# SyncE asks for every weight block as soon as its slot is free, without a cap of four blocks under way

**Trace summary.** The page is one execution under the profiler, slowest core; times in us unless marked ns, Lnnn a source line. Parts: engine busy times, 40 slices in busy tenths (PEclk is TensorE's granted clock), DMA queues, the critical chain, the costliest instruction groups (busy, mean ns, idle before and its releaser), DMA issues.

```text
span 273.0 us, 7600 instructions; the slowest of 8 cores (266.3 to 273.0 us)
## 1 busy us (share of the span) xinstructions
PE 242.9 (89%) x3225; PEld 189.5 (69%) x3225; DVE 175.1 (64%) x368; ACT 111.4 (41%) x173; POOL 41.5 (15%) x21
## 2 busy tenths in 40 slices
PE   8899999998899999999998699888999778993670
PEld 3788888787778888778886433677877667883450
DVE  1529922588879879787787802755566764753845
ACT  3537221034663573553357300342444433433720
POOL 0749943300033006003000000000000000000000
PEclk9999999999999999999999799999999999997777
DMA  6999999999675485858768999999998999989101
GB/s 151 281 357 316 332 335 310 301 316 267 217 231 147 170 255 205 248 159 288 194 198 230 308 315 306 289 280 328 318 321 295 285 303 312 289 251 345 67 2 38
DMA packets 20169, 69.35 MB, mean 254 GB/s; under 512 B 2273, under 2 KB 2529, under 8 KB 20135
## 3 DMA queue, kind: packets, MB, share of 16 engines
q1 hardware_dynamic: 20135, 68.86, 80.8%
HBM read 68.58 MB, written 0.26 MB: 252 GB/s over the span
## 4 chain that ended last, share of the span: by engine, by line
PE 74%; DVE 11%; issue 5%; DMA 5%; ACT 4%; SPq 0%; DVEq 0%; ACTq 0%
PE ps L833 71%; DMA ring<-w_stream_in 5%; PE ps L972 2%; DVE ring_lo L770 1%; ACT w_hi L416 1%; DVE sb_t L686 1%; DVE k_parts L653 1%; DVE r_parts L741 1%; DVE bn_parts L811 1%; DVE k_sums L597 0%; DVE y L809 0%; DVE r_rows L738 0%; DVE sb_z L664 0%; DVE sb_t L689 0%; DVE f_low L589 0%
## 5 line engine op out<-in xcount | busy, mean ns | idle before, releaser
L400 POOL TENSOR_TENSOR ring_lo<-ring,w_hi 128x1024 fp32r<-128x1024 f32 x16 | 40.1, 2518 | 86.7 <-ACT w_hi L416 79.3
L416 ACT ACTIVATE w_hi<-ring 128x1024 fp32r<-128x1024 f32 x30 | 31.0, 1049 | 23.8 <-DMA ring<-w_stream_in 20.7
L833 PE MATMUL ps<-x1T,ring 128*64 128x66 f32 (+1 forms) x992 | 34.3, 227 | 6.3 <-DVE a_raw L778 4.6
L833 PEld LDWEIGHTS ps<-x1T,ring 128*64 128x64 f32 x992 | 32.0, 140 | 10.9 <-issue 10.8
L833 PE MATMUL ps<-x_hi,w_hi 128*128 128x512 f32 x72 | 29.0, 403 | 0.0
L833 PE MATMUL ps<-x_lo,w_hi 128*128 128x512 f32 x72 | 28.1, 391 | 0.0
L770 DVE TENSOR_TENSOR ring_lo<-ring,w_hi 128x1024 fp32r<-128x1024 f32 x15 | 18.2, 1224 | 13.0 <-ACT w_hi L416 13.0
L833 PE MATMUL ps<-own,ring 128*64 128x66 f32 x768 | 25.6, 222 | 0.0
L833 PEld LDWEIGHTS ps<-own,ring 128*64 128x64 f32 x768 | 23.9, 137 | 1.7 <-issue 1.6
L550 DVE TENSOR_TENSOR x_lo<-x_raw,x_hi 128x512 fp32r<-128x512 f32 x8 | 16.2, 2059 | 13.7 <-ACT x_hi L421 13.7
L833 PE MATMUL ps<-x_hi,ring_lo 128*128 128x512 f32 x64 | 24.9, 390 | 0.0
(11 more groups left out here) (126 smaller groups left out, 373.7 us busy)
## 6 DMA issues: line engine op xcount, KB each, us to landing
ring<-w_stream_in SPq DMA_DIRECT2D x102, 512.0 KB, 7.1
ring_x<-w_stream_in SPq DMA_DIRECT2D x16, 512.0 KB, 7.3
x_raw<-xT_in SPq DMA_DIRECT2D x8, 256.0 KB, 9.7
ring_h<-w_stream_in SPq DMA_DIRECT2D x4, 512.0 KB, 6.9
ring<-w_stream_in SPq DMA_DIRECT2D x2, 256.0 KB, 4.4
vb_row<-rows_in SPq DMA_DIRECT2D x1, 512.0 KB, 9.1
ln_rows<-rows_in SPq DMA_DIRECT2D x2, 256.0 KB, 8.8
own<-x_own_in SPq DMA_DIRECT2D x1, 264.0 KB, 14.5
```

Source lines behind the costliest of these rows:

```text
L400: nc.gpsimd.tensor_tensor(low(n), raw(n), plain(w_hi[:, j % HI_SLOTS, :]), ALU.subtract).then_inc(lo_ready, 1)
L416: nc.scalar.activation(w_hi[:, j % HI_SLOTS, :], raw(n), ACT.Copy).then_inc(hi_ready, 1)
L833: return nc.tensor.matmul(out_, lhs, rhs, start=start, stop=stop, skip_group_check=True)
```

**Starting point.**

| what | before |
|---|---|
| time, median of 3 runs | 272.25 us (272.16 to 289.01) |
| the profiled execution's own time | 274.86 us |
| its span on the slowest core, core 5 | 273.0 us (all cores: 266.3 to 273.0) |
| TensorE products busy | 242.9 us, 89% of the span |
| VectorE, ScalarE, GpSimd busy | 64%, 41%, 15% |
| read from HBM by one core | 68.58 MB, 252 GB/s over the span |
| a 512 KB block into the ring, issue to landing | 7.1 us median |
| mean granted TensorE clock, dies 0 and 1 | 0.971, 0.972 of full speed |

**Task.**

```python
h = jnp.einsum('bsd,dn->bsn', x, w_in[l]) + b_in[l]
q_sb, k_sb, v_sb, q_fx, k_fx, v_fx, f_logit, g_sb, g_fx = jnp.split(h, SPLIT_POINTS, axis=-1)
o_sb = stick_breaking_attention(...)      # 8 heads of 64
o_fx = forgetting_attention(...)          # 8 heads of 64
y_sb, y_fx = ...                          # o_sb @ w_proj_sb, o_fx @ w_proj_fox
merged = jax.nn.sigmoid(g_sb) * y_sb + jax.nn.sigmoid(g_fx) * y_fx
mix = jnp.einsum('bsd,de->bse', merged, w_out[l])
x = layer_norm(DEEPNORM_ALPHA * x + mix, ln1_g[l], ln1_b[l])
u = jnp.einsum('bsd,df->bsf', x, w_up[l])  # 1024 -> 2 x 2816
u_gate, u_val = jnp.split(u, 2, axis=-1)
a = jax.nn.gelu(causal_depthwise_conv(u_gate, w_conv[l], b_conv[l]), approximate=False) * u_val
x = layer_norm(DEEPNORM_ALPHA * x + a @ w_down[l], ln2_g[l], ln2_b[l])
```

**Modification.** SyncE no longer waits for the arrival of block n - 4 ahead of the load of block n. Its waits for the slot stay as they are. The constant goes with it.

```diff
--- before.py
+++ after.py
@@ -84,7 +84,6 @@
 N_UP = {block: N_FFN + i for i, block in enumerate(FFN)}
 N_BLOCKS = N_FFN + len(FFN)
 RING = 20
-IN_FLIGHT = 4
 X_SLOTS, H_SLOTS = 8, 2
 SLOTS = RING + X_SLOTS + H_SLOTS
 
@@ -355,9 +354,6 @@
                 elif SLOT[n] >= RING:
 
                     used(sp, n_key(UNITS - 1))
-                if n >= RING:
-
-                    arrived(sp, n - IN_FLIGHT)
                 sp.dma_start(raw(n), w_stream[n, :, :]).then_inc(raw_in[SLOT[n]], 16)
 
             for k in range(KB):
```

**Effect.** Change in run time: +1.7%.

Without the cap the kernel took 276.0 to 277.7 us (median 276.5) against 272.2 us: 1.0167 times the time before, 95% interval 1.009 to 1.0243. It is slower, where 268.9 us was forecast.

A forecast was written before the change was run, and what follows sets the result against it. From 143 us on, arrivals of weight blocks were taken to bound the kernel. Only filling the DMA engines' resting time was counted, 3.4 us: 272.25 - 3.4 = 268.9 us, range 262.5 to 274.5 us.

The forecast's parts named there:

- Up to 143 us the cap decides next to nothing: From 77 to 143 us the freed slot comes last, so the stream reaches about the same block with or without the cap.
- The weight stream gets ahead by filling the DMA engines' idle time, 3.4 us: From 143 to 245 us, transfer time in which DMA engines rest gets filled: 62 x 0.01 + 40 x 0.07 = 3.4 us.
- The larger gain that the prediction had named for a deeper queue: If queue depth caused the early 336 GB/s, 102 us of stream would shrink by 12.8 us, ending near 260 us; doubted.
- An earlier stream moves the end nearly one for one: After 143 us the tail of splits and products follows a late block's arrival, so earlier weights bring almost equal savings.
- 7.2 us of "issue": From 175 to 248 us, 9.9% of the chain of waits is TensorE with nothing to do, 7.2 us.
- The late arrival of a weight block: From 175 to 248 us, 10.0% of the chain of waits is the arrival of a late block, 7.3 us.
- DMA engines that run ahead take bandwidth from the block that is needed next, 275 us: Engines finishing their share early move later blocks, slowing the block TensorE needs: 3% of 102 us adds 3 us, 275 us.

**Why the prediction was wrong.**

The kernel became slower, 276.5 us against 272.2 (ratio 1.0167, 1.009 to 1.0243), where 268.9 us was forecast. The main cause: TensorE rests at the ends of the pieces of its own program, and without the cap on weight blocks under way the packet with the next piece starts later in the feed-forward part, 4.35 us instead of 3.77 (means) after TensorE enters the piece before it. A piece is 256 instructions, a packet of 16 KB on queue q8 (26 packets, 0.43 MB), and during such a packet 15.0 packets of weights are under way and not 16.1 (after; 14.9 and not 15.7 before). TensorE runs through a piece in about 6.3 us, while that wait, 1.1 us of transfer and 1.4 us until TensorE goes on add up to 6.8 us, and its rests at ends of pieces grow from 6.20 to 8.67 us per core. The runs show the wait to go with the cap from 143 us on and with the traffic of weights: 4.41 us with the cap up to 143 us alone, 3.61 us with it from 143 us on alone, 2.12 us with most gate and value weights not loaded.

- **Up to 143 us the cap decides next to nothing: right.** From 77 us on a slot came free after the arrival that the cap asked for. With the cap kept up to 143 us alone the kernel took 276.4 us, all of the loss; with the cap kept from 143 us on alone, 271.8 us, none of it.
- **The weight stream gets ahead by filling the DMA engines' idle time, 3.4 us: near in size by luck.** The last weights landed 4.8 us earlier, 246.6 us against 251.4 (means of the cores). The 0.93 share from which most of the 3.4 us was worked out belonged to the slowest core; the mean of all cores from 205 to 238 us was 0.99 before and 1.00 after. What rose was the rate at nearly the same share, from 300 to 317 GB/s between 143 and 205 us. The larger gain that the prediction had named for a deeper queue, 336 GB/s and an end near 260 us, did not come.
- **An earlier stream moves the end nearly one for one: wrong, and this is the step that failed.** It took 7.2 us of "issue" in the chain of waits (idle time of TensorE for which the profile shows no cause) for time that an earlier stream of weights would give back. They were waits on TensorE's program: they stand where a piece ends (five rests, 7.1 of the 7.2 us), and they all but vanished (0.20 us per core, with a time of 264.8 us) when, without the cap, most gate and value weights weren't loaded and TensorE ran the same instructions on another tile. The late arrival of a weight block, 7.3 us of the chain and taken for as much again, kept TensorE itself idle for 4.6 us on core 5, the slowest and the one that the prediction read, and for 1.7 us at most on the others; over all cores the rests that don't stand at ends of pieces went down by only 0.9 us (4.06 to 3.13 us).
- **The sum as it was.** The feed-forward part on TensorE, mean of the cores, went from 86.6 to 88.1 us: +2.5 us of rests at ends of pieces, -0.9 us of other rests. The time is that of the slowest core, and there it shows in full: core 2, which begins that part late in both kernels (178.3 and 178.5 us), took 84.5 us for it before and 89.1 after, +4.6 us, of which the rests at ends of pieces are 5.9 to 9.9 us, +4.0 us. So the end went from 273.0 us (core 5) to 275.9 us (core 2). The execution of before that was traced is 2.6 us above its median, so its rests are probably more than usual. Two other kernels, measured on one chip in executions near their medians, leave less open: with the cap kept only from 143 us on the time was 271.8 us, the rests at ends of pieces 4.37 us and the feed-forward part 83.8 us, and with the cap kept only up to 143 us 276.4, 8.52 and 88.6 us. That is 4.6 us of time for 4.2 us of these rests.
- **On the other side, DMA engines that run ahead take bandwidth from the block that is needed next, 275 us: the time was near by luck, the cause was another.** The engines do run ahead: from 143 to 245 us the last of a weight block's sixteen completions came 2.1 us (median, all cores) after the first before and 3.5 us after, and the next block's first completion came ahead of it for 75% and 98% of the blocks. No run shows the 3% that the 275 us were worked out with. The feared loser was a block of weights; the loser was the program. Beyond eight blocks the loss doesn't grow with depth either: a cap of eight took 277.1 us with the same rests, 8.67 us, as no cap.

Why four blocks under way leave the program's pieces a shorter wait while the mean DMA share is nearly the same (0.98 against 0.99) isn't settled. That the wait falls with the traffic is shown at lower shares: 2.52 us at 0.74 with a cap of two, 2.12 us at 0.67 with most gate and value weights not loaded.

**What to carry to other kernels.**

Before a rest named "issue" is booked as a wait for data, count the instructions between such rests: a constant count (here 256, of which 125 are products and as many weight loads) and an instruction packet that lands before each rest ends (here 1.4 us before, median) were the signs in this kernel that the engine waited for its program. It needs the DMA engines for its program of short instructions as well as for its data (15.0 packets of weights under way during a packet of program, 16.1 around it), and a cap on loads under way was worth more than the rate that it cost (300 GB/s instead of 317): at four blocks, where at two TensorE waited for weights (63.3% of the chain for blocks of the ring alone) and at eight nothing was gained (277.1 us). The faster stream, 317 GB/s instead of 300, did not pay, as a wait for an arrival of more than 1.7 us stood on one core alone (4.6 us, on core 5 before).

**What the hardware showed that was not expected.**

- The short products of the feed-forward part use up 16 KB of program in about 6.3 us, and a packet of program lands about 5 us after TensorE enters the piece before it (3.77 us of wait and 1.18 us of transfer, means before) with another 1.4 us (median) before TensorE goes on: 6.35 us in all, so the fetch is on the edge even with the cap of four.
- From 143 to 205 us two blocks under way moved 225 GB/s at a DMA share of 0.74, four 300 at 0.98, eight 317 at 0.99, and no cap no more than eight (means of the cores).
- Where TensorE ran on a tile that stays in place and with little traffic, a piece of 256 instructions took 5.96 us (median) without the rest at its end, against 6.24 us after the change; the runs don't tell which of the two does that.
